# Both head pairs' values by one product per token tile

## The edit

The values of both head pairs now come from one group per token tile: the panels v_m0 and v_m1 lie in neighbouring homes and move together as 512 columns (`values`). All value groups follow z_sc; key tiles 2 and 3 and the queries 2 and 3 move ahead, among the last attention steps. Key tile 2 gets an input buffer of its own. The value tiles are made in the order 7, 4, 5, 0, 1, 2, 3, 6, and the state of both pairs is summed in the same rounds, pair 0 in bank 5 and pair 1 in bank 7. Each pair's own scores and values move with that. Both pairs' `inter`, sums, norms and transposes come at the end, after the last state product; VectorE's sums take four heads at once. out2 lies in a third home inside `ht` and is fetched once value tile 5 is done; the right half of the output takes one product for each of its two panels. x_own and the norm's weights are fetched last.

```diff
 HOME = {"k_s": "S0", "mem_k": "S1", "mem_v": "S2", "v_s": "T", "k_m0": "S1", "q_c": "S2", "q_s": "S0", "q_m0": "S2",
-        "v_m0": "S0", "k_m1": "S1", "q_m1": "S2", "z_s": "K", "z_c": "T", "v_m1": "S0", "o_m0": "S2", "z_m0": "K",
-        "z_m1": "T", "o_m1": "S1", "out2": "S2", "out3": "K", "out0": "H0", "out1": "H1"}
+        "k_m1": "S0", "q_m1": "S2", "v_m0": "S1", "z_s": "K", "v_m1": "S2", "z_c": "T", "o_m0": "S0", "z_m0": "K",
+        "z_m1": "T", "out2": "H2", "o_m1": "S0", "out3": "K", "out0": "H0", "out1": "H1"}
...
+BANK |= {"k_m20": 2, "k_m21": 3, "q_m2": 0, "q_m3": 1, "k_m30": 2, "k_m31": 3, "z_sc": 0}
+V_ORDER = [OWN, 4, 5, 0, 1, 2, 3, 6]
+V_BANKS = (1, 2, 3)
+BANK |= {f"v_m{t}": V_BANKS[n % 3] for n, t in enumerate(V_ORDER[:3])}
+BANK |= {"oz0": 0}
+BANK |= {f"v_m{t}": V_BANKS[n % 3] for n, t in enumerate(V_ORDER) if n >= 3}
+BANK |= {"oz1": 0, "out_b": 3, "out_a": 1}
...
-CONV = [("k", 0), ("q", 0), ("q", 1), ("k", 1), ("q", 2), ("q", 3), ("k", 2), ("k", 3)]
-ROUNDS = [(0, 1), (2, 3), (4, 5), (6,)]
+CONV = [("k", 0), ("q", 0), ("q", 1), ("k", 1), ("k", 2), ("q", 2), ("q", 3), ("k", 3)]
+ROUNDS = [(4, 5), (0, 1), (2, 3), (6,)]
...
-        v_m = [place(again(r_v[p]), f"v_m_{p}", [P, NT, 2, VW]) for p in range(2)]
+        v_m = place({"at": r_v[0]["base"], "end": r_v[1]["end"]}, "v_m", [P, 2, NT, 2, VW])
+        k2_in = place(again(r_v[0]), "k2_in", [P, S])
...
             panel("q_m0")
...
             panel("k_m1")
             panel("q_m1")
+            panel("v_m0")
             sp.wait_ge(z_done, H)
             panel("z_s")
+            panel("v_m1")
             sp.wait_ge(av_done, H)
             panel("z_c")
...
             panel("o_m0")
             panel("z_m0")
             panel("z_m1")
+            sp.wait_ge(pj_done, G["v_m5"] + 1)
+            panel("out2")
             panel("o_m1")
...
+            panel("out3")
+            sp.wait_ge(pj_done, G["v_m1"] + 1)
+            panel("out0")
+            sp.wait_ge(pj_done, G["v_m3"] + 1)
+            panel("out1")
+            sp.wait_ge(kv_done, 2 * len(ROUNDS))
+            sp.wait_ge(n_done, 2)
             sp.dma_start(x_own[:, :], x[PRIOR:S, :]).then_inc(s_end, 16)
             sp.dma_start(gpost[:, :], bass.AP(g_post.tensor, 0, [[0, P], [1, D]])).then_inc(s_end, 16)
...
-            def token_part(name, panel, t, part):
+            def values(t, part):
                 if part == 0:
-                    open_group(name)
-                last = product(bank(BANK[name], PW), lambda i, k: htp[i][:, k, P * t:P * t + P],
-                               lambda j, k: w_part(panel, j)[:, k, :], WEIGHTS_MOVE, (panel,), KT * part, KT * part + KT)
+                    open_group(f"v_m{t}")
+                panels = ("v_m0", "v_m1")
+                last = product(bank(BANK[f"v_m{t}"]).rearrange("p (a n) -> p a n", a=2),
+                               lambda i, k: htp[i][:, k, P * t:P * t + P], lambda j, k: two_panels(panels, j, k),
+                               WEIGHTS_MOVE, panels, KT * part, KT * part + KT)
                 if part == 2:
                     last.then_inc(pj_done, 1)
...
+            key_part(2, 0, 0)
             sb_turn(2, 0)
...
+            key_part(2, 0, 1)
             sb_turn(2, 1)
...
+            key_part(2, 0, 2)
+            key_part(2, 1, 0)
             sb_values(2)
             sb_turn(3, 0)
+            key_part(2, 1, 1)
+            key_part(2, 1, 2)
+            own_queries(2)
+            sb_turn(3, 1)
+            own_queries(3)
+            sb_values(3)
+            key_part(3, 0, 0)
+            key_part(3, 0, 1)
+            key_part(3, 0, 2)
+            key_part(3, 1, 0)
+            own_scores(0)
+            key_part(3, 1, 1)
+            key_part(3, 1, 2)
+            own_tokens("z_sc", ("z_s", "z_c"))
+            def all_values(t):
+                for part in range(3):
+                    values(t, part)
+            all_values(OWN)
+            turn_keys(0, 0)
+            all_values(4)
+            own_values(0)
+            all_values(5)
+            own_tokens("oz0", ("o_m0", "z_m0"), 0, KT)
+            own_scores(1)
+            turn_keys(0, 1)
+            own_tokens("oz0", ("o_m0", "z_m0"), KT, 3 * KT)
+            turn_sc()
+            add_state(0, 0)
+            values(0, 0)
+            own_values(1)
+            turn_keys(1, 0)
             values(0, 1)
+            add_state(0, 1)
             values(0, 2)
...
+            turn_keys(1, 1)
+            all_values(1)
+            values(2, 0)
+            add_state(1, 0)
+            turn_keys(2, 0)
+            values(2, 1)
+            add_state(1, 1)
+            values(2, 2)
+            turn_keys(2, 1)
+            all_values(3)
+            values(6, 0)
+            add_state(2, 0)
+            turn_keys(3, 0)
+            values(6, 1)
+            add_state(2, 1)
+            values(6, 2)
+            turn_keys(3, 1)
+            own_tokens("oz1", ("o_m1", "z_m1"), 0, 5)
+            add_state(3, 0)
+            add_state(3, 1)
+            own_tokens("oz1", ("o_m1", "z_m1"), 5, 12)
             inter(0)
...
             inter(1)
...
+            own_tokens("oz1", ("o_m1", "z_m1"), 12)
...
             def output_b(ks, first, last_of_all):
                 for k in ks:
                     for n, (i, j) in enumerate(PASSES):
-                        ins = pe.matmul(bank(BANK["out_b"]).rearrange("p (a n) -> p a n", a=2), y_part(k, i),
-                                        two_panels(("out2", "out3"), j, k), start=(first and k == ks[0] and n == 0),
-                                        stop=(last_of_all and k == ks[-1] and n == 2))
+                        for a in range(2):
+                            ins = pe.matmul(bank(BANK["out_b"], PW, PW * a), y_part(k, i),
+                                            w_part(f"out{2 + a}", j)[:, k, :],
+                                            start=(first and k == ks[0] and n == 0 and a == 0),
+                                            stop=(last_of_all and k == ks[-1] and n == 2 and a == 1),
+                                            skip_group_check=True)
...
+            early = [4, 5, 6, 7]
+            pe.wait_ge(yt_high, 1)
+            pe.wait_ge(yt_low, 1)
+            open_group("out_b")
+            wait_low("out2")
+            wait_low("out3")
+            output_b(early, True, False)
+            open_group("out_a")
+            wait_low("out1")
+            output_a(early[:2], True, False)
+            for p in range(2):
+                turn_m(p)
+            output_a(early[2:], False, False)
             pe.wait_ge(yt_high, 2)
             pe.wait_ge(yt_low, 2)
...
+            output_b([0, 1], False, False)
+            output_a([0, 1], False, False)
...
+            def copy_values(t):
+                name, n = f"v_m{t}", V_ORDER.index(t)
+                if n == 0:
+                    act.wait_ge(cv_out, conv_no("k", 2))
+                    act.wait_ge(av_done, H)
                 act.wait_ge(pj_done, G[name] + 1)
...
+                func(v_m[:, :, t, :, 0:DH], bank(BANK[name]).rearrange("p (a h e) -> p a h e", a=2, h=2), ACT.Copy,
...
+            high("z_s")
             sb_turned(3, 1)
...
             conv_sigmoid("k", 1)
...
+            conv_first("k", 2)
+            high("v_m0")
             conv_first("q", 2)
             conv_first("q", 3)
+            high("z_c")
+            high("v_m1")
+            conv_sigmoid("k", 2)
             conv_sigmoid("q", 2)
             conv_sigmoid("q", 3)
...
             act.wait_ge(pj_done, G["z_sc"] + 1)
             func(gates[:, HALF:D], bank(BANK["z_sc"]), ACT.Sigmoid, scale=own_rs).then_inc(zsc_sig, 1)
...
+            conv_first("k", 3)
+            high("o_m0")
+            copy_values(OWN)
...
+            copy_values(6)
+            high("out1")
+            gate_sigmoid(1)
+            norm_factors(2, slice(2 * H, 3 * H))
...
+            low("q_m1")
             conv_gate("k", 0)
+            dve.wait_ge(mem_sums_done, 1)
+            conv_scale("k", 2)
             conv_taps("k", 1)
...
+            conv_gate("q", 0)
+            conv_gate("q", 1)
+            low("z_s")
             dve.wait_ge(av_done, H)
             dve.tensor_copy(os_[:, :, :].rearrange("p h e -> p (h e)"), bank(7)).then_inc(os_ready, 1)
...
             conv_gate("k", 1)
+            conv_scale("q", 2)
+            conv_scale("q", 3)
+            low("v_m0")
+            low("z_c")
+            conv_taps("k", 2)
+            conv_taps("q", 2)
+            conv_taps("q", 3)
+            low("v_m1")
+            conv_gate("k", 2)
+            conv_gate("q", 2)
+            conv_gate("q", 3)
+            dve.wait_ge(cv_out, conv_no("k", 2))
+            dve.memset(v_m[:, :, :, :, DH:VW], 1.0).then_inc(ones_set, 1)
+            conv_scale("k", 3)
...
+            def head_sums():
+                for h in range(H):
+                    p = h // 2
+                    dve.wait_ge(inter_done, p + 1)
```

(86 more changed lines are left out.)

239 lines of the change are left out of this document (69 added, 170 removed).

## The program it belongs to

```python
u = rmsnorm(x, g_pre) @ w_in      # q_m k_m v_m o_m z_m (512 each), gates, q_s k_s v_s z_s q_c z_c (256 each)
qk = silu(causal_dwconv(concat(q_m, k_m)))              # width 4
h_m = mlstm_chunkwise(q_m, k_m, v_m, i, f)              # 4 heads x 128
y_m = sigmoid(o_m) * head_rmsnorm(h_m) * silu(z_m)
y_s = head_rmsnorm(stick_breaking_attention(q_s, k_s, v_s)) * silu(z_s)     # 4 heads x 64
y_c = head_rmsnorm(memory_cross_attention(q_c, mem)) * silu(z_c)            # 4 heads x 64
x = x + rmsnorm(concat(y_m, y_s, y_c) @ w_out, g_post)
```

## Where the time went without the edit

| | |
|---|---|
| median of 3 runs | 242.73 us |
| the profiled execution | 241.93 us |
| its span, first to last instruction, slowest core (core 0) | 240.2 us |
| spans of the eight cores | 239.0 to 240.2 us |
| granted TensorE clock, mean of each core | 0.992 to 0.998 |
| ScalarE busy, VectorE busy | 121.0 us, 152.5 us |

### Its profile

The page is one execution under the profiler, slowest core; times in us unless marked ns, Lnnn a source line. Parts: engine busy times, 40 slices in busy tenths (PEclk is TensorE's granted clock), DMA queues, the critical chain, the costliest instruction groups (busy, mean ns, idle before and its releaser), DMA issues.

```text
span 240.2 us, 3721 instructions; the slowest of 8 cores (239.0 to 240.2 us)
## 1 busy us (share of the span) xinstructions
PE 230.7 (96%) x1501; PEld 207.1 (86%) x1501; DVE 152.5 (63%) x231; ACT 121.0 (50%) x165; POOL 22.8 (10%) x34
## 2 busy tenths in 40 slices
PE   7799999999999999999999999999999999999990
PEld 7567899999998778998999999888889899998870
DVE  0468649548999539486986695457976994213414
ACT  2566598336572386255371980415337657540321
POOL 4000000000000000000000000000000007995000
PEclk9999999999999999999999999999999999999997
DMA  5999999997015920000194224500292888500002
GB/s 121 313 319 350 335 313 346 333 313 250 0 33 127 287 79 0 3 0 0 63 276 191 60 115 175 177 1 3 60 288 98 232 287 263 176 0 3 0 0 87
DMA packets 9664, 36.48 MB, mean 152 GB/s; under 512 B 1072, under 2 KB 3632, under 8 KB 7088
## 3 DMA queue, kind: packets, MB, share of 16 engines
q1 hardware_dynamic: 9360, 36.09, 47.3%
q10 hardware_dynamic: 288, 0.16, 0.5%
HBM read 34.68 MB, written 0.52 MB: 147 GB/s over the span
## 4 chain that ended last, share of the span: by engine, by line
PE 90%; DMA 5%; SPq 2%; DVE 1%; ACT 1%; issue 0%; DVEq 0%
PE ps L503 67%; DMA x_raw<-in_x_t 5%; PE ps L656 3%; PE ps L752 3%; PE ps L899 2%; PE ps L907 2%; PE ps L667 2%; PE ps L648 1%; PE ps L671 1%; PE ps L740 1%; SPq L385 1%; PE ps L636 1%; PE ps L637 1%; PE ps L700 1%; SPq L384 1%; DVE ht L1206 1%
## 5 line engine op out<-in xcount | busy, mean ns | idle before, releaser
L503 PE MATMUL ps<-ht,w 128*128 128x512 f32 x288 | 71.8, 399 | 1.9 <-ACT ht L934 1.7
L503 PE MATMUL ps<-w,ht 128*128 128x256 f32 (+1 forms) x480 | 71.8, 307 | 0.0
L503 PEld LDWEIGHTS ps<-w,ht 128*128 128x128 f32 x480 | 64.7, 191 | 3.8
L503 PEld LDWEIGHTS ps<-ht,w 128*128 128x128 f32 x288 | 52.1, 188 | 15.2 <-DVE ht L1206 2.0
L934 ACT ACTIVATE w<-w_raw_S 128x2048 fp32r<-128x2048 f32 (+2 forms) x18 | 27.5, 1530 | 18.0 <-DMA w_raw_S<-in_w_in 7.7
L1217 DVE TENSOR_TENSOR w<-w_raw_S,w 128x2048 fp32r<-128x2048 f32 x12 | 27.5, 2291 | 10.6 <-ACT w L934 9.9
L503 PE MATMUL ps<-wvs,ht 128*128 128x264 f32 x192 | 23.8, 285 | 0.0
L472 POOL TENSOR_TENSOR w<-w_raw_S,w 128x512 fp32r<-128x512 f32 x4 | 5.0, 1296 | 195.7 <-ACT w L934 195.7
L503 PEld LDWEIGHTS ps<-wvs,ht 128*128 128x128 f32 x192 | 23.6, 189 | 0.0
L934 ACT ACTIVATE sb_room<-ps 128x1024 f32<-128x1024 f32 (+1 forms) x16 | 12.6, 812 | 19.8 <-PE ps L648 16.2
L1206 DVE SCALAR_TENSOR_TENSOR ht<-x_raw,pt,ht 128x1024 fp32r<-128x1024 f32 (+1 forms) x9 | 10.4, 1165 | 12.8 <-ACT ht L934 12.7
(11 more groups left out here) (226 smaller groups left out, 304.4 us busy)
## 6 DMA issues: line engine op xcount, KB each, us to landing
w_raw_S<-in_w_in SPq DMA_DIRECT2D x10, 1024.0 KB, 7.5
x_raw<-in_x_t SPq DMA_DIRECT2D x7, 512.0 KB, 11.1
w_raw_S<-in_w_mem_kv SPq DMA_DIRECT2D x2, 1024.0 KB, 19.0
xr<-in_x SPq DMA_DIRECT2D x2, 1024.0 KB, 26.9
xr<-in_x SPq DMA_DIRECT2D x1, 2048.0 KB, 17.8
w_raw_K<-in_w_in SPq DMA_DIRECT2D x2, 1024.0 KB, 9.9
w_raw_T<-in_w_in SPq DMA_DIRECT2D x2, 1024.0 KB, 7.9
x_raw<-in_w_out SPq DMA_DIRECT2D x2, 1024.0 KB, 7.5
```

The lines of the kernel that those rows point to most:

```text
L503: last = pe.matmul(dst, stat(i, k), move(j, k), start=(n == 0), stop=(n == 3 * KT - 1))
```

## On the chip

The kernel needs nearly the same time, 0.42% less.

The changed kernel takes 241.49 us (median of 6 runs, 241.24 to 241.61); beside it the kernel before took 242.38 (6 runs, 242.13 to 243.09). The ratio is 0.9958 (95%: 0.9944 to 0.9973): 0.9 us, 0.4% faster.

A forecast was written before the change was run, and what follows sets the result against it. TensorE, busy 230.7 of 240.2 us, was taken as the bound. Products -1.8 and a stall of +1.0 gave -0.8 us, from the median 242.73 to 241.9 us; range 240.5 to 243.9.

The forecast's parts named there:

- The products: TensorE's products without waits: wide values and run cuts -2.1, the output's right half +0.3, sum -1.8 us.
- The stall: Between first and second value tile, TensorE waits about 1.0 us for conv_scale of key tile 3, behind z_c's late fetch.
- a sign of being wrong: The stall at another place, or, from the start of tile 4, TensorE standing anywhere over 0.2 us.
- hardly late: First value tile: v_m1's low part done at 157.3 us, wanted by TensorE at 157.2.
- The tail: After oz1: sums, norms and turns of both pairs hidden behind 4.25 us of early output products, costing 0.
- The rival of a late y: Tail: the wait on the turned parts opens by 0.7 us through engine handovers; -0.1, 242.6 us; chance 0.13.
- The rest of the middle: Behind tile 4 up to the tail: no late wait, 0.6 to 6 us of cover, costing 0.
- z_c sooner or later still: Two rivals on z_c's landing: by 144.0, no stall, 240.9 us, chance 0.20; at 147.6, stall 3.5, 244.4 us, chance 0.14.

The follow-up runs named there:

- the experiment: Both edits, with each value group made by two products of 256 columns in place of one of 512, against both edits alone: 245.28 against 244.09 us.
- Without GpSimd: out1's low part made by VectorE instead of GpSimd, against the changed kernel: 240.92 us, ratio 0.9942 to the kernel before.
- z_c first: z_c's fetch sent ahead of v_m1's instead of behind it, against the changed kernel: 241.28 us, ratio 0.9951 to the kernel before.
- the last run: The changed kernel unaltered, measured again on the third chip: 244.53 us, ratio 0.9988 to the kernel before.
- both edits: Changed kernel with conv_taps("k", 2) ahead of low("z_c") and out1's low part on VectorE: 244.09 us (second chip), 245.30 and 245.17 (third).

## Review

### Why the prediction was right, and where it was not

The time, 241.49 for 241.9, and the mechanism of its main term and of its stall are as forecast. That the sum came out so well is in part luck: the tail cost 0.7 more than forecast and the stall, on the median core, 0.7 less.

- **The products (-1.8).** Right, a little small: the stretch without stall and without the tail's wait is 146.24 against 148.23, -2.0. The parts fit: the output products begin 134.24 after the first scores instead of 136.59, -2.35, of which the 0.22 for pair 0's turn is only moved: -2.1, as the sum had it for values and runs. Inside that, two small errors cancel: the wide products alone are 2.05 by the experiment, in which the runs are cut as in the changed kernel, where the sum had 2.3, and the 0.2 that it set against them for more runs does not show. From the first output product to the end it is 12.0 instead of 11.64, +0.36, where the sum had +0.3 for the right half and the moved turn would add its 0.22.
- **The stall (+1.0).** Right in mechanism, and step by step on the slowest core: z_c lands 10.07 after v_m1's fetch left (10.1 taken from the pair), 8.3 after its own issue; low("z_c") starts at 146.73 after an idle of 2.16 (147.0, some 2.3); `conv_scale` is reached at 158.67 (159.1). The price is of one core, though: by core it is 0 to 1.0, and removing it was worth 0.3 to 0.4 in time. The sum took the size at one landing, when each core has its own. Its place was more than half missed as well, which the prediction had named as a sign of being wrong: the 48 wide products up to the turn of key tile 0 take 11.48 on core 6 and 10.89 on core 4, which has no stall, and the turn to the next product 0.73 against 0.35. So 0.59 is lost at v_m1's low part, which the text called hardly late, and only 0.38 at the bank of key tile 3.
- **The tail (0).** This is the step that failed. The text gives "three small steps 0.6" behind the four sums, which is what they take in the kernel before with GpSimd idle (0.16, 0.16 and 0.17, start to start 0.6), and the paragraph ahead of that one has GpSimd splitting out1 past the end of oz1, which is the same moment. These steps took 1.10 + 1.21 + 0.18. The outputs came 4.7 and 5.2 behind the first output product, not 3.25 and 3.85, and were wanted at 4.28 (4.25 by the sum): pair 0 late by 0.4, pair 1, whose turn is wanted 0.22 later, by 0.7; together that cost 0.71. So TensorE stood for more than 0.2 behind the second value tile, which the prediction had named as a sign of being wrong. Without GpSimd the outputs came at 3.5 and 4.0, near the sum. The rival of a late y had the price, 0.7, and the wrong ground: it blamed handovers between engines, and what it held against itself, that every step is priced by a row of its own kind, is just what did not hold.
- **The rest of the middle (0).** Right: TensorE's lists show no further wait for another engine between the first scores and the end.
- **z_c sooner or later still.** Without a stall are cores 4 and 1 of the profiled run, the two that get z_c first. Later still did not happen: the latest of the two profiled runs on the first chip, ScalarE's start at 144.99, is ahead of the 145.9 from which it would have turned slower. Held back by hand it costs what that rival's slope says.

With the median core's terms, -2.0 + 0.7 + 0.3 = -1.0, and the medians moved by -0.9. For the slowest core of the profiled run it is -2.0 + 0.7 + 1.0 = -0.3, and the two profiled runs differ by 0.44. What is left open: the 0.16 by which the output part is cheaper than its terms, and why the measured time follows the median core's stall more than the latest core's. Two things on record bear on it. In the four other profiled runs of the first chip the slowest core is the one whose scores start last (at 86.20 to 86.67), whatever its stall. And with z_c first the piece from the last output product to the end of the span is 5.93 to 6.34, where it was 5.54 to 5.83 on the eight cores of after (5.55 to 6.08 in the second profile): the last store of the output takes 2.33 to 2.74 to land, where it took 1.94 to 2.23. So a part of what the stretch gains is lost behind it. Why those stores take longer is not shown.

### What to carry to other kernels

Price a moved step by what will run beside it in its new place: a duration from the trace holds only for the neighbours that it had there, above all for VectorE operations with all inputs in SBUF once GpSimd works at the same time. Where a wait hangs on a fetch, price it per core and expect a spread; here it was enough to let the waiting engine do other queued work first. Read TensorE's weight loads beside its matmuls: two waits that the one list shows as 0.3 each stand at 0.7 and 1.0 in the other, and cost 0.6 and 0.7.

### What the runs showed of the hardware that I had not expected

- A VectorE step of four elements per partition, 0.16 us alone, took 1.10 and 1.21 beside GpSimd, each until a GpSimd instruction ended.
- On two of the three chips the granted clock falls mainly in two places of the run, between 23 and 58 and between 152 and 174 us, and nearly always in pairs of cores alike (0 and 1, 2 and 3, and so on). In windows of 5 us it reads 0.81 there, between the levels of 1.2 and 2.4 GHz. On core 4 of the last run that is from 155 to 170 us, behind 95 us in which TensorE was busy all the time (75.00 of the 75 us from 60 to 135, 25.00 of the next 25). On the first chip the same kernels hold 1.00 from 20 to 220 us.
- With z_c held back, on the second chip, TensorE is busy 22.7 to 23.6 of the 25 us from 135 to 160, and seven of eight cores hold 1.00 there; with both edits on the same chip none of the eight does, and with both edits and the narrow products four do. That could mean that the clock gives back part of what a closed gap saves. It is not shown: the narrow products close the gap as well and still leave four cores at 1.00, and no run changed the gap alone on a core that dips.
